# RMS statistic of the projection: half of the sum over features moved from TensorE to GpSimd

## The chip, the cores and the metric

The kernel runs as one program on the eight cores of one Trainium2 chip. The cores work on different query rows and exchange nothing. The metric is the device time of the slowest core in microseconds; several executions of the kernel are summed up by their median.

## What is computed

The reference is one transformer layer over 16384 tokens of 1024 features: an RMS norm, a projection to queries, keys, values and gates, three kinds of sparse attention and a sliding-window attention, an output projection, and an MLP. What matters here is its first step alone, the norm and the key and value products that use it:

```
y = xf * lax.rsqrt(jnp.mean(xf * xf, axis=-1, keepdims=True) + RMS_EPS)
u = (y * g.astype(jnp.float32)).astype(x.dtype)
... = jnp.split(u @ w_in[l], IN_OFFSETS, axis=-1)
```

Every core computes keys and values of all 16384 tokens, so this step is done in full on each core.

## The kernel before

The kernel has four stages with a barrier of all engines behind each (`end_stage`): `stage_a`, the projection; `stage_c`, the rest of the queries and the compressed keys; `stage_d`, the attention, ordered by a planner (`AttnPlan`) that has no part in the projection; and `stage_ef`, gates, output projection and MLP. The change touches `stage_a` alone. Its order is written out by hand, one function per engine (`pool`, `sp`, `act`, `dve`, `pe`), with semaphores between them; every engine runs its instructions in the order in which they stand.

**Blocks.** `stage_a` goes through 32 blocks (`tb`) of 512 tokens. Features lie on partitions: 1024 features are eight feature tiles (`kc`) of 128, so a block is a tile of 128 x 8 x 512 fp32, 2 MB. Two such tiles, `xt` (`xq` in the rows), are used in turn; even blocks use the first, odd blocks the second.

**Loads.** SP's queue (`load`, line 447) brings a block in two halves of four feature tiles. The halves of block `tb` wait until VectorE has normalised the same halves of block `tb - 2` (lines 445 and 446). Between the loads SP's queue stores the results of earlier blocks.

**Statistic.** ScalarE squares each half into `sq`, bf16 (`square`, line 509). `sq` is the memory of `WQ[1]`, a weight that is loaded behind the last block, and stands as WQ in the rows. There is one `sq` for all blocks. TensorE multiplies each of the eight feature tiles of `sq` with a matrix of ones and adds them up in `p_st` (`stat`, line 606): this sums the squares over all features and spreads the sum over all partitions. The first four products wait for the first square, the last four for the second. ScalarE turns the sum into the inverse root, `rs`, by a logarithm and an exponential (`root`, lines 516 and 518).

**Normalisation.** VectorE computes `uT = xt * gain * rs` in eight instructions, one per feature tile, from two operands in SBUF and one column of gains (`normed`, line 553; `uT` stands as uTw in the rows).

**Products.** TensorE works off a block in this order: `p_kcn` (line 626), whose eight products follow the normalisation tile by tile; then the statistic of the NEXT block; then `p_vcn` and `p_ks` (line 626), `p_w` (line 636), in odd blocks a second product into `p_kcn` (line 641), and the value products `p_v` (line 655). Even blocks have narrower `p_w` and `p_v` than odd ones, so the work repeats in pairs of blocks. ScalarE evicts `p_kcn` and `p_vcn` (line 534) and then squares the block after the next; VectorE evicts the others.

**GpSimd** has little to do here (`pool`, lines 412 to 438): it writes constants, issues the weight loads of the stage, copies for each pair of blocks two small columns of flags into a store tile (lines 427 and 428) once the stores of two pairs before are out, and issues casting DMAs of later weights and tables: the first half of w_Q behind pair 7 (line 430), tables behind pairs 8 to 13 (lines 433 and 436), the second half of w_Q once the last statistic is done (line 438).

Of the kernel before, what the change touches and what calls it, by code (L numbers as in the profile page):

```python
# [9 lines left out]
ALU = mybir.AluOpType  # L10
# [216 lines left out]
def build():  # L227
    nc = bass.Bass("TRN2", target_bir_lowering=False)
    PE, DVE, ACT, POOL, SP = nc.tensor, nc.vector, nc.scalar, nc.gpsimd, nc.sync
# [57 lines left out]
    def sem(name):  # L287
        return root.enter_context(nc.semaphore(name))
# [12 lines left out]
    with root:  # L301
        sb, ps_ = maker(root)
        ones = sb("ones", [128, 128], BF16)
# [66 lines left out]
        def stage_a():  # L370
# [6 lines left out]
            sq = WQ[1]  # L377
# [6 lines left out]
            p_st, p_kcn, p_vcn, p_ks, p_w, p_v0 = (psA(n) for n in ("p_st", "p_kcn", "p_vcn", "p_ks", "p_w", "p_v0"))  # L384
            p_v1 = psA("p_v1", [128, 2, 512])
            p_qa = [p_st, p_ks, p_vcn, p_kcn]
            NB = 32

            def group(i, tb):


                if i == 0:
                    return 2 * (tb // 4) + 1, tb // 4, tb % 4
                m = (tb + 2) // 4
                return 2 * m, m, tb - max(0, 4 * m - 2)
# [3 lines left out]

            wk_in, wv_in, ww_in, hv_sem = sem("wk_in"), sem("wv_in"), sem("ww_in"), sem("hv_in")  # L400
            xt_in = [[sem(f"xt{i}{h}_in") for h in range(2)] for i in range(2)]
            squared, stat_done, ln_done, rs_done, u_done = sem("a_squared"), sem("a_stat"), sem("a_ln"), sem("a_rs"), sem("a_u")
            kcn_mm, vcn_mm, ks_mm, v_mm = sem("a_kcn_mm"), sem("a_vcn_mm"), sem("a_ks_mm"), sem("a_v_mm")
            kw_mm, k2_mm = sem("a_kw_mm"), sem("a_k2_mm")
# [4 lines left out]
            own_out = [sem("own0_out"), sem("own1_out")]  # L409

            def pool():
                POOL.memset(ones[:], 1.0).then_inc(init_done, 1)
                POOL.memset(epst[:], EPS).then_inc(init_done, 1)
                POOL.dma_start(out=WK[:], in_=w_K.ap()).then_inc(wk_in, 16)
                POOL.memset(VA[:, :, :, 64:65], 1.0).then_inc(init_done, 1)
                POOL.wait_ge(xt_in[0][1], 16)
                POOL.dma_start(out=WW[:], in_=w_W.ap()).then_inc(ww_in, 16)
                POOL.dma_start(out=WV[:], in_=w_V.ap()).then_inc(wv_in, 16)
                POOL.memset(VCf[:], 0.0).then_inc(init_done, 1)
                POOL.wait_ge(init_done, 4)  # L420
                POOL.memset(VC[:, :, :, 64:65], 1.0).then_inc(init_done, 1)
                POOL.wait_ge(hv_sem, 16)
                for j in range(16):
                    b = j % 2
                    if j >= 2:
                        POOL.wait_ge(own_out[b], 32 * (j // 2))
                    POOL.tensor_copy(vst[b][:, 0:5, :, 64], hvs[:, j, :].unsqueeze(2).broadcast_to([128, 5, 2])).then_inc(hv_done, 1)
                    POOL.tensor_copy(vst[b][:, 5:7, :, 64], hvs[:, j, 3:5].unsqueeze(2).broadcast_to([128, 2, 2])).then_inc(hv_done, 1)
                    if j == 7:
                        POOL.dma_start(out=WQ[0][:], in_=w_Q.ap()[:, 0:512].rearrange("(kc p) n -> p kc n", p=128)).then_inc(wq_in[0], 16)  # L430
                    if j in (8, 9):
                        src_d, dst_d = ((nt_win, ntw_d), (nt_swa, nta_d))[j - 8]
                        POOL.dma_start(out=dst_d.ap(), in_=src_d.ap()).then_inc(tab_cast, 16)
                    if j in (10, 11, 12, 13):
                        cut = slice(2 * (j - 10), 2 * (j - 10) + 2)
                        POOL.dma_start(out=nts_d.ap()[:, cut], in_=nt_sel.ap()[:, cut]).then_inc(tab_cast, 16)
                POOL.wait_ge(stat_done, 2 * NB)
                POOL.dma_start(out=WQ[1][:], in_=w_Q.ap()[:, 512:1024].rearrange("(kc p) n -> p kc n", p=128)).then_inc(wq_in[1], 16)

            def sp():  # L440
# [61 lines left out]
            def act():  # L502
                def square(tb):
                    s = tb % 2
                    for h in range(2):
                        ACT.wait_ge(xt_in[s][h], 16 * (tb // 2 + 1))
                        if tb:
                            ACT.wait_ge(stat_done, 2 * (tb - 1) + h + 1)
                        ACT.activation(sq[:, 4 * h:4 * h + 4, :], xt[s][:, 4 * h:4 * h + 4, :], AF.Square).then_inc(squared, 1)  # L509

                def root(tb):
                    s = tb % 2
                    ACT.wait_ge(stat_done, 2 * tb + 2)
                    if tb >= 2:
                        ACT.wait_ge(u_done, 8 * (tb - 1))
                    ACT.activation(rs[s][:], p_st[:], AF.Ln, scale=1.0 / D, bias=epst[:, 0:1]).then_inc(ln_done, 1)  # L516
                    ACT.wait_ge(ln_done, tb + 1)
                    ACT.activation(rs[s][:], rs[s][:], AF.Exp, scale=-0.5).then_inc(rs_done, 1)  # L518

                ACT.preload_act_table_set("natural_log_exp_and_others")  # L520
                square(0)
                ACT.wait_ge(init_done, 2)
                root(0)
                square(1)
                for tb in range(NB):
                    s = tb % 2
                    if tb + 1 < NB:
                        root(tb + 1)
                    for i, (pp, mm_done) in enumerate(((p_kcn, kcn_mm), (p_vcn, vcn_mm))):
                        ACT.wait_ge(mm_done, tb + 1)  # L530
                        use, _, place = group(i, tb)
                        if place == 0 and use >= 3:
                            ACT.wait_ge(stg_out[use % 3], 16 * (use // 3))
                        ACT.activation(stg[use % 3][:, :, 32 * place:32 * place + 32], pp[:].rearrange("p (n r) -> p r n", r=16),
                                       AF.Copy).then_inc(stg_done, 1)
                    if tb + 2 < NB:
                        square(tb + 2)
                for n in range(0, NQA, 2):
                    ACT.wait_ge(q_mm, n + 1)
                    ACT.activation(qst[n], p_qa[n][:], AF.Copy, scale=SCALE).then_inc(q_copied[0], 1)  # L540
# [57 lines left out]

            def pe():
                def stat(tb):  # L600
                    for h in range(2):
                        PE.wait_ge(squared, 2 * tb + h + 1)
                        if tb and h == 0:
                            PE.wait_ge(ln_done, tb)
                        for kc in range(4 * h, 4 * h + 4):
                            mm = PE.matmul(p_st[:], ones[:], sq[:, kc, :], start=(kc == 0), stop=(kc == 7))  # L606
                        mm.then_inc(stat_done, 1)

                PE.wait_ge(init_done, 1)
                stat(0)  # L610
                PE.wait_ge(wk_in, 16)
                for tb in range(NB):
                    s = tb % 2
                    j = tb // 2
                    u = uT[s]
                    for i, (pp, mm_done) in enumerate(((p_kcn, kcn_mm), (p_vcn, vcn_mm), (p_ks, ks_mm))):
# [6 lines left out]
                        for kc in range(8):  # L623
                            if i == 0:
                                PE.wait_ge(u_done, 8 * tb + kc + 1)
                            mm = PE.matmul(pp[:], WK[:, kc, 128 * i:128 * i + 128], u[:, :, kc, :], start=(kc == 0), stop=(kc == 7))  # L626
# [8 lines left out]
                    for kc in range(8):  # L635
                        mm = PE.matmul(p_w[:, 0:512 - 128 * t0], WW[:, kc, 0:128], u[:, t0:4, kc, :], start=(kc == 0), stop=(kc == 7))
                    mm.then_inc(kw_mm, 1)
                    if s == 1:
                        PE.wait_ge(stg_done, 2 * tb + 1)
                        for kc in range(8):  # L640
                            mm = PE.matmul(p_kcn[:, 0:256], WW[:, kc, 128:256], u[:, 2:4, kc, :], start=(kc == 0), stop=(kc == 7))
# [6 lines left out]
                    for t4 in range(4):  # L648
# [5 lines left out]
                        for kc in range(8):  # L654
                            mm = PE.matmul(pv, u[:, t4, kc, :], WV[:, kc, 0:w], start=(kc == 0), stop=(kc == 7))  # L655
# [10 lines left out]
            with es:  # L666
                pool()
                sp()
                act()
                dve()  # L670
                pe()
                end_stage()
# [998 lines left out]
        with esP:  # L1671
            with esQ:
                stage_a()
                stage_c()
            stage_d()
# [105 lines left out]
```

## Time and profile before

| | |
|---|---|
| median of 3 runs | 2676.4 us (2673.2 to 2681.0) |
| the profiled execution, its own time | 2683.3 us |
| its span, first to last instruction of the slowest core (core 5) | 2681.7 us |
| spans of the eight cores | 2667.4 to 2681.7 us |
| TensorE matmul busy | 2391.8 us (89%) |
| ScalarE, VectorE busy | 1693.6 us (63%), 900.8 us (34%) |
| GpSimd busy | 135.4 us (5%) |
| mean granted TensorE clock of core 5 | 0.985 |

Rows of a timeline give the start, the duration, the engine, the line of the kernel, the operation with its output and input, and, in square brackets, how long the engine had been idle before it and what ended that. PE is TensorE, ACT ScalarE, DVE VectorE, POOL GpSimd, and SPq the queue of DMA issues of SyncE; a row of SPq lasts as long as the issue (x2: from the first to the second of two), not as long as the transfer. Rows of the chain give the start, the duration and the instruction that everything behind it waited for. Matmuls overlap one another, so a duration of one is longer than the distance to the next.

### The profile page before, as it was taken

How to read it: one execution, taken by the hardware profiler on the slowest of the kernel's cores; microseconds unless marked ns; L12 is line 12 of the kernel's file. 1: busy time of each engine (PE TensorE's matmuls, PEld its weight loads, DVE VectorE, ACT ScalarE, POOL GpSimd, SP SyncE). 2: the span in 40 equal slices, each digit the busy share in tenths (PEclk: the TensorE clock that was granted, in tenths of full speed). 3: DMA queues.
4: the chain of work that ended last, by engine and by line, in shares of the span. 5: the costliest groups of instructions: out<-in, count | busy, mean ns of one | idle time of the engine just before them, and what ended most of it. 6: DMA issues, size and time to landing. Idle time of an engine off the chain costs nothing.

```text
span 2681.7 us, 63580 instructions; the slowest of 8 cores (2667.4 to 2681.7 us)
## 1 busy us (share of the span) xinstructions
PE 2391.8 (89%) x23856; PEld 1609.4 (60%) x23856; DVE 900.8 (34%) x2191; ACT 1693.6 (63%) x1892; POOL 135.4 (5%) x242
## 2 busy tenths in 40 slices
PE   6999999888888888888888888888779979999998
PEld 3555554345555555555555555555568868888887
DVE  4777672056333322231221111120015542332222
ACT  4554441167888889999999998999724433332232
POOL 0000002500000000000000000000000000000000
PEclk9999999999999999999999999999989999999999
DMA  8899978822222221222221222111173352111100
GB/s 225 249 257 251 258 215 195 157 57 57 43 44 41 38 41 26 44 39 29 42 42 27 39 30 30 21 21 64 44 229 95 111 180 87 37 44 49 33 17 33
DMA packets 164741, 237.56 MB, mean 89 GB/s; under 512 B 63680, under 2 KB 137536, under 8 KB 155072
## 3 DMA queue, kind: packets, MB, share of 16 engines
q1 hardware_dynamic: 134096, 169.46, 22.0%
q0 software_dynamic: 30208, 63.86, 13.9%
q8 instruction: 204, 3.34, 0.5%
q14 instruction: 89, 0.73, 0.1%
q10 hardware_dynamic: 144, 0.16, 0.0%
HBM read 222.78 MB, written 73.20 MB: 110 GB/s over the span
## 4 chain that ended last, share of the span: by engine, by line
PE 57%; ACT 25%; issue 7%; DMA 5%; DVE 4%; ACTq 1%; POOL 1%; SPq 0%; DVEq 0%; POOLq 0%
ACT PT L1028 23%; PE psS L1076 10%; PE pG L1464 6%; PE pZ L1487 4%; PE pU L1487 4%; PE psS L1078 4%; PE pG L1378 4%; PE p_v L655 3%; PE pU L1464 3%; PE psO L1093 2%; DMA xq<-xb 2%; PE pZ L1403 2%; PE p_vcn L626 2%; PE p_st L606 2%; PE p_ks L626 2%
## 5 line engine op out<-in xcount | busy, mean ns | idle before, releaser
L1028 ACT ACTIVATE PT<-psS 128x1024 bf16<-128x1024 f32 (+1 forms) x1216 | 1168.8, 1010 | 129.5 <-PE psS L1078 87.6
L1076 PE MATMUL psS<-QA,KT 127*128 127x512 bf16 (+1 forms) x2176 | 666.8, 378 | 144.7 <-ACT PT L1028 105.1
L1093 PEld LDWEIGHTS psO<-VAf,PT 128*128 128x128 bf16 x8704 | 410.0, 97 | 261.3 <-issue 7.4
L1093 PE MATMUL psO<-VAf,PT 128*128 128x65 bf16 x8704 | 442.7, 193 | 0.7 <-ACT PT L1028 0.6
L1212 DVE COPY OT<-psO 128x260 f32<-128x260 f32 x128 | 54.8, 428 | 860.8 <-PE psO L1093 857.4
L1076 PEld LDWEIGHTS psS<-QA,KT 127*128 127x128 bf16 (+1 forms) x2176 | 148.4, 96 | 237.5 <-issue 219.9
L553 DVE SCALAR_TENSOR_TENSOR uTw<-xq,gn,rs 128x512 bf16<-128x512 f32 x256 | 172.5, 745 | 115.6 <-ACT rs L518 115.6
L509 ACT ACTIVATE WQ<-xq 128x2048 bf16<-128x2048 f32 x64 | 121.0, 1910 | 74.8 <-DMA xq<-xb 74.8
L1653 DVE TENSOR_TENSOR GH<-yT 128x512 bf16<-128x512 bf16 x128 | 54.3, 424 | 316.5 <-ACT yT L1569 316.5
L1464 PE MATMUL pG<-u,W1m 128*128 128x256 bf16 x1376 | 158.5, 273 | 0.0
L1078 PE MATMUL psS<-uTw,ident 128*128 128x512 bf16 x384 | 146.4, 381 | 0.0
L1464 PEld LDWEIGHTS pG<-u,W1m 128*128 128x128 bf16 x1376 | 134.6, 98 | 15.6
L1487 PE MATMUL pZ<-GH,KT 128*128 128x256 bf16 x1024 | 114.4, 273 | 0.0
L1487 PE MATMUL pU<-GH,KT 128*128 128x256 bf16 x1024 | 114.4, 273 | 0.0
L655 PE MATMUL p_v<-WV,uTw 128*128 128x128 bf16 (+3 forms) x1024 | 111.5, 267 | 0.0
L1497 ACT ACTIVATE GH<-pG 128x512 bf16<-128x512 f32 x64 | 38.2, 597 | 112.1 <-PE pG L1378 111.9
L1487 PEld LDWEIGHTS pZ<-GH,KT 128*128 128x128 bf16 x1024 | 100.2, 98 | 11.6
L1487 PEld LDWEIGHTS pU<-GH,KT 128*128 128x128 bf16 x1024 | 100.2, 98 | 11.6
L1569 ACT ACTIVATE yT<-pG 128x512 bf16<-128x512 f32 x86 | 51.3, 596 | 84.0 <-PE pG L1464 80.7
L516 ACT ACTIVATE rs<-p_st,epst 128x512 f32<-128x512 f32 x32 | 22.0, 687 | 124.7 <-PE p_st L606 124.7
L655 PEld LDWEIGHTS p_v<-WV,uTw 128*128 128x128 bf16 x1024 | 83.4, 98 | 19.8
L1601 DVE TENSOR_TENSOR tE<-pU,GH 128x512 f32<-128x512 f32 x64 | 44.0, 688 | 144.6 <-PE pU L1390 144.4
(222 smaller groups left out, 2893.2 us busy)
## 6 DMA issues: line engine op xcount, KB each, us to landing
xq<-xb SPq DMA_DIRECT2D x64, 1024.0 KB, 9.0
w_d<-w_m POOLq DMA_DIRECT2D x64, 256.0 KB, 4.1
xoE<-xT_own SPq DMA_DIRECT2D x8, 1024.0 KB, 6.9
W1m<-w_d POOLq DMA_DIRECT2D x2, 4096.0 KB, 25.7
ht_d<-xoE SPq DMA_DIRECT2D x8, 1024.0 KB, 7.4
KT<-w_d POOLq DMA_DIRECT2D x2, 4096.0 KB, 16.0
QA<-qn_d SPq DMA_DIRECT2D x88, 64.0 KB, 3.0
xoE<-ht_d SPq DMA_DIRECT2D x5, 1024.0 KB, 6.2
```

The lines of the kernel that those rows point to most:

```text
L509: ACT.activation(sq[:, 4 * h:4 * h + 4, :], xt[s][:, 4 * h:4 * h + 4, :], AF.Square).then_inc(squared, 1)
L553: DVE.scalar_tensor_tensor(uT[s][:, :, kc, :], xt[s][:, kc, :].rearrange("p (t n) -> p t n", t=4), gn[:, 0, kc:kc + 1], rs[s][:].rearrange ...
L626: mm = PE.matmul(pp[:], WK[:, kc, 128 * i:128 * i + 128], u[:, :, kc, :], start=(kc == 0), stop=(kc == 7))
L655: mm = PE.matmul(pv, u[:, t4, kc, :], WV[:, kc, 0:w], start=(kc == 0), stop=(kc == 7))
L1028: ACT.activation(probs(q), psS[q % 2][:, 0:pair.width, :].rearrange("p a c -> p (a c)"), AF.Exp).then_inc(exp_done, 1)
L1076: mm = PE.matmul(psS[q % 2][:, h2, :], lhsT, rhs, start=True, stop=not biased)
L1078: mm = PE.matmul(psS[q % 2][:, h2, :], ident[:], bias, start=False, stop=True)
L1093: mm = PE.matmul(psO[ps.bank][:, 65 * h:65 * h + 65], pr[:, h2 * 512 + 128 * h:h2 * 512 + 128 * h + 128], v, start=(pair.start and h2 == 0 ...
L1212: DVE.tensor_copy(OT[ps.no % NOT][:].rearrange("p h e -> p (h e)"), psO[ps.bank][:, 0:260]).then_inc(evacuated, 1)
L1378: mm = PE.matmul(pG[n % 2][:, a, :], Wg[:, kc, a, fc * 128:(fc + 1) * 128], uE[eb % 2][:, :, kc, :], start=(kc == 0), stop=(kc == 7))
L1464: mm = PE.matmul(pH[n % 3][:, b, :], W1m[:, kc, hc * 128:(hc + 1) * 128], u2[:, kc, :], start=(kc == 0), stop=(kc == 7))
L1487: mm = PE.matmul(pF[m % 2][:, b, :], W2m[m // 2][:, hc, c0:c0 + 128], hid[:, hc, :], start=(hc == 0), stop=(hc == 31))
```

## The change

GpSimd adds feature tiles 4 to 7 of the squares onto tiles 0 to 3, in place and in bf16, in two instructions per block (tiles 4 and 5 onto 0 and 1, tiles 6 and 7 onto 2 and 3), each 128 partitions x 1024 elements. Both stand behind one wait for both squares of the block. TensorE then multiplies four tiles with the ones instead of eight: the first two products wait for the first add, the last two for the second. `stat_done` now counts once per block. On GpSimd's queue the adds of blocks 0 and 1 stand ahead of the first flag copies, and those of blocks 2j + 2 and 2j + 3 between the flag copies of pair j and the DMAs that are issued with them.

```diff
             def pool():
+                def add_halves(tb):
+                    POOL.wait_ge(squared, 2 * tb + 2)
+                    for a in range(2):
+                        lo, hi = sq[:, 2 * a:2 * a + 2, :], sq[:, 2 * a + 4:2 * a + 6, :]
+                        POOL.tensor_tensor(lo, lo, hi, ALU.add).then_inc(summed, 1)
...
                 POOL.dma_start(out=WV[:], in_=w_V.ap()).then_inc(wv_in, 16)
+                add_halves(0)
                 POOL.memset(VCf[:], 0.0).then_inc(init_done, 1)
+                add_halves(1)
...
                     POOL.tensor_copy(vst[b][:, 5:7, :, 64], hvs[:, j, 3:5].unsqueeze(2).broadcast_to([128, 2, 2])).then_inc(hv_done, 1)
+                    for tb in (2 * j + 2, 2 * j + 3):
+                        if tb < NB:
+                            add_halves(tb)
                     if j == 7:
...
-                POOL.wait_ge(stat_done, 2 * NB)
+                POOL.wait_ge(stat_done, NB)
...
                         if tb:
-                            ACT.wait_ge(stat_done, 2 * (tb - 1) + h + 1)
+                            ACT.wait_ge(stat_done, tb)
                         ACT.activation(sq[:, 4 * h:4 * h + 4, :], xt[s][:, 4 * h:4 * h + 4, :], AF.Square).then_inc(squared, 1)
 
                 def root(tb):
                     s = tb % 2
-                    ACT.wait_ge(stat_done, 2 * tb + 2)
+                    ACT.wait_ge(stat_done, tb + 1)
...
                 def stat(tb):
-                    for h in range(2):
-                        PE.wait_ge(squared, 2 * tb + h + 1)
-                        if tb and h == 0:
-                            PE.wait_ge(ln_done, tb)
-                        for kc in range(4 * h, 4 * h + 4):
-                            mm = PE.matmul(p_st[:], ones[:], sq[:, kc, :], start=(kc == 0), stop=(kc == 7))
-                        mm.then_inc(stat_done, 1)
+                    if tb:
+                        PE.wait_ge(ln_done, tb)
+                    for kc in range(4):
+                        if kc % 2 == 0:
+                            PE.wait_ge(summed, 2 * tb + kc // 2 + 1)
+                        mm = PE.matmul(p_st[:], ones[:], sq[:, kc, :], start=(kc == 0), stop=(kc == 3))
+                    mm.then_inc(stat_done, 1)
```

## Rows read from the trace of the kernel before

**Rows 1.** Windows: us, busy us by engine, granted clock, DMA share, GB/s
```profile
46.00:189.00 143.00, 143.00 (x927) 81.96 (x925) 106.04 (x196) 71.87 (x73) 6.99 (x13) 1.00 0.87 244
189.00:330.00 141.00, 134.82 (x841) 75.33 (x839) 96.08 (x178) 66.63 (x67) 6.91 (x15) 0.96 0.97 254
330.00:389.00 59.00, 59.00 (x387) 33.89 (x385) 43.39 (x81) 29.77 (x32) 3.08 (x7) 1.00 0.80 241
```

**Rows 2.** The chain that ended last, value products: start us, us, what
```profile
47.98 4.43 PE p_v L655 x32
...
189.13 4.43 PE p_v L655 x32
...
329.80 2.21 PE p_v L655 x32
```

**Rows 3.** The chain in one pair of blocks, statistics of blocks 11 and 12
```profile
148.24 1.73 PE p_st L606 x8
...
157.81 1.74 PE p_st L606 x8
```

**Rows 4.** Timeline, 140 to 178 us: start, us, engine, line, operation [idle before, releaser]
```profile
140.64 2.98 SPq L447 DMA_DIRECT2D xq<-xb  x2
...
154.68 1.91 ACT L509 ACTIVATE WQ<-xq 128x2048 bf16<-128x2048 f32 x1 [0.38 <-DMA xq<-xb]
154.72 2.98 SPq L447 DMA_DIRECT2D xq<-xb  x2
...
161.35 5.39 DVE L553 SCALAR_TENSOR_TENSOR uTw<-xq,gn,rs 128x512 bf16<-128x512 f32 x8 [1.56 <-ACT rs L518]
...
164.17 2.98 SPq L447 DMA_DIRECT2D xq<-xb  x2
...
165.57 1.91 ACT L509 ACTIVATE WQ<-xq 128x2048 bf16<-128x2048 f32 x1 [1.68 <-DMA xq<-xb]
```

**Rows 5.** Groups of GpSimd by line and shape, memsets: busy us, mean ns
```profile
L940 POOL MEMSET Mtok<- 128x640 bf16 x2 | 1.2, 626 | 0.0
...
L419 POOL MEMSET VCf<- 128x1040 bf16 x1 | 1.0, 992 | 0.0
```

**Rows 6.** Timeline, GpSimd's casts beside VectorE, 133 to 135 and 156 to 158
```profile
132.36 1.41 DVE L553 SCALAR_TENSOR_TENSOR uTw<-xq,gn,rs 128x512 bf16<-128x512 f32 x2
...
133.76 0.20 POOL L428 CAST vst<-hvs 128x4 bf16<-128x4 f32 x1
...
155.22 2.07 DVE L553 SCALAR_TENSOR_TENSOR uTw<-xq,gn,rs 128x512 bf16<-128x512 f32 x3
...
156.62 0.73 POOL L428 CAST vst<-hvs 128x4 bf16<-128x4 f32 x1
```

**Rows 7.** The chain at the start: statistic of block 0, square of block 2
```profile
19.68 1.88 PE p_st L606 x4
...
38.85 1.92 ACT WQ L509
```

**Rows 8.** Timeline, 262 to 306 us: loads, second squares, blocks 22 and 24
```profile
264.30 2.98 SPq L447 DMA_DIRECT2D xq<-xb  x2
...
279.79 1.91 ACT L509 ACTIVATE WQ<-xq 128x2048 bf16<-128x2048 f32 x1 [1.13 <-DMA xq<-xb]
...
287.82 2.98 SPq L447 DMA_DIRECT2D xq<-xb  x2
...
304.71 1.91 ACT L509 ACTIVATE WQ<-xq 128x2048 bf16<-128x2048 f32 x1 [1.20 <-DMA xq<-xb]
```

**Rows 9.** Timeline of TensorE, 296 to 332 us: pauses and what follows them
```profile
306.76 1.02 PE L606 MATMUL p_st<-WQ,ones 128*128 128x512 bf16 x4 [0.89 <-ACT WQ L509]
307.62 1.89 PE L626 MATMUL p_vcn<-uTw,WKw 128*128 128x512 bf16 x8
...
323.19 1.02 PE L606 MATMUL p_st<-WQ,ones 128*128 128x512 bf16 x4 [2.34 <-ACT WQ L509]
324.05 3.48 PE L626 MATMUL p_vcn<-uTw,WKw 128*128 128x512 bf16 x8
```

More of the change, by code:

```diff
@@ L401, in stage_a @@
             xt_in = [[sem(f"xt{i}{h}_in") for h in range(2)] for i in range(2)]
+            summed = sem("a_summed")
             squared, stat_done, ln_done, rs_done, u_done = sem("a_squared"), sem("a_stat"), sem("a_ln"), sem("a_rs"), sem("a_u")
```

## The prediction

> **What bounds the projection now.** I read the stage in three steps. First the busy time in three stretches [rows 1]: the projection is the first stage, and between 46 and 189 us TensorE is busy without a gap at full granted clock, while the 16 DMA engines have a share of 0.87. From 189 to 330 us DMA has 0.97 and TensorE has lost 6.2 us. So TensorE sets the pace outside the middle, and DMA is close behind it everywhere. Second the chain that ended last [rows 2]: the value products of block 1 (47.98) and block 13 (189.13) are six pairs of blocks apart, 141.15 / 6 = 23.53 us a pair; from block 13 to block 24 (329.80) 5.5 pairs take 140.67, that is 25.58 each. I call the first pace clean; it holds for 9.5 pairs (6 before 189.13, 3.5 after 329.80). Third the chain inside one pair [rows 3]: it is all TensorE, and the sixteen products of the statistic take 1.73 + 1.74 = 3.47 us of the 23.53. Half of them are to go: TensorE's own work falls to 21.79 a pair, and 1.74 x 15 = 26 us are what could be won at most.
>
> **The loop that stands behind TensorE.** A block's x buffer is loaded, squared, used for the statistic, normalised, and loaded again two blocks later; this loop has to fit into one pair too. I measure it from the end of the statistic, S. For block 11 S is 149.97 and for block 12 159.55 [rows 3]; the normalisation of block 12 starts 1.80 later at 161.35 and lasts 5.39 [rows 4], so it ends 7.2 after S. The second half's load leaves SP's queue 0.4 after the end of the normalisation (164.17 + 2.98 against 166.74) [rows 4]. From there to the start of the second square is L. For block 13 L is 165.57 - 157.70 = 7.87, for block 12 it is 154.68 - 143.62 = 11.06 [rows 4]; both squares waited for DMA, so L is the real landing. Then 1.91 for the square, some 0.1 for the signal and 0.87 for the last four products. Before: 10.5 + L = 18.4 (odd blocks) and 21.6 (even), both under 23.53. The statistic of block 12 could have begun at 156.6 and began at 157.81 [rows 3], behind TensorE's products of the block before. The slack of the even loop is only some 1.9 us, and the change lays two adds into it.
>
> **The add, priced.** No row has GpSimd adding two tensors. Its memsets are the nearest work: 1040 elements a partition take 992 ns, 640 take 626 ns [rows 5], that is 0.915 ns an element and 0.04 us fixed. An add of 1024 elements writes as much and reads twice as much. Lower end: reads cost nothing beside the write, 0.98 us. Upper end: two reads and a write all in turn, 2.85 us. If the two reads take turns and the write lies beside them, 1.9 us. I take 2.3, between this and the upper end, since the memset row, the nearest, shows only the cheapest third of the work. The Trainium skill (GPSIMD Engine Reference, section 3.1, Elementwise) gives 4497 ns for an add of 2048 fp32 elements; an estimate from it is 2.25 us for 1024, and the sum below would be some 2 us smaller by it; no run here shows it yet.
>
> **The change, part by part.**
> - Four products fewer per block: -1.74 us a pair on TensorE, which counts only where TensorE is last.
> - Two adds per block. Neither may begin before both squares are done (POOL waits for both), so 2 x 2.3 + 0.1 stand between the second square and the last two products (0.45). The loop becomes 7.2 + 0.4 + L + 1.9 + 4.7 + 0.45 = 14.65 + L: 22.5 for odd blocks, 25.7 for even ones. The even loop now exceeds both 23.53 and 21.79.
> - What L does then: the even load lands late because the odd one issued before it is still landing beside it (the odd load, issued when the other buffer has landed, takes 7.87). For every microsecond that the loop outgrows the old pair, that neighbour is a microsecond further out of the way; I take this off L. Then P = 25.7 - (P - 23.53), P = 24.6, or +1.1 a pair; 9.5 pairs: **+10.5 us**.
> - The wait sits in TensorE's in-order queue: the statistic of the next block stands ahead of this block's v and selection-key products, and these are held with it. TensorE then pauses 24.6 - 21.8 = 2.8 us a pair. ScalarE's root waits for the statistic as before, and the evictions behind it too; they are in the loop already.
> - ScalarE's squares now wait for the whole statistic of the block before. ScalarE's own order has the root of that block ahead of them, so that costs nothing.
> - GpSimd and VectorE: the casts of GpSimd took 0.73 us where VectorE was normalising and 0.20 us where it was not [rows 6]; I read this as GpSimd waiting for an instruction of VectorE to end. At the forecast pace successive S lie alternately 13.1 apart (TensorE's own work there: 23.53 - 9.58 - 0.87) and 11.5; the adds begin 5.2 before S and the normalisation of the block before ends 7.2 after its S, so they overlap by 0.9 us in every other block: one instruction of VectorE, up to one add (2.3) on the odd loop: 22.5 + 2.3 = 24.8, about the even one. I add nothing; the other end is a rival.
> - The start: block 0's last four products took 1.88 us at 19.68, two take half; its adds come on top: 4.7 - 0.94 = +3.8 [rows 7]. Block 2 is late too (its second square at 38.85 ends just ahead of its products) [rows 7]: 4.7 - 0.43 = +4.3. Together **+8.1 us**, paid once.
> - The middle stretch: L was 279.79 - 267.28 = 12.51 for block 22 and 304.71 - 290.80 = 13.91 for block 24 [rows 8]. The loop is 27.2 and 28.6; with the same relief against 25.58, P is 26.4 and 27.1, on average +1.14: 5.5 pairs, **+6.3 us**.
> - POOL's queue: behind the adds now stand the small casts of the next pair and the weight and table DMAs. The first cast of w_Q moves from behind the copies of pair 7 to behind the adds of block 17, about a pair of blocks later, the table casts likewise. Both are first read behind the last block. Their traffic moves from a DMA share of 0.97 towards one of 0.80 [rows 1]; I count that as nothing, at best the 6.2 us that TensorE lost there. POOL's wait for the stores of two pairs before stays ahead of need by most of a pair. SP's queue issues the same loads in the same order. The stages behind the projection keep their work.
>
> **Sum.** 10.5 + 8.1 + 6.3 = 25 us slower. The profiled execution took 2683.3 us and would take 2708; it stands 6.9 above the median of the runs, 2676.4, so on the median **2701 us**, +0.9%.
>
> **Rivals.**
> - *The adds and the normalisation exclude each other* (slower still). For: [rows 6] shows GpSimd held; the spacing of S was 9.58 in every other block [rows 3], which would make the overlap 2.8 us and let both adds fall into the normalisation. Each holds VectorE for 2.3, the loop grows by 4.6, half of it relieved by L: +2.3 a pair more, (1.1 + 2.3) x 15 + 8.1 + 4.6 = +64: 2740. Against: the longer pair moves them apart. It decides where successive S lie under 12.4 apart. The Trainium skill (SBUF — State Buffer, section Who interferes with whom) says that a VectorE instruction with two SBUF inputs and a GpSimd instruction that reads SBUF block each other for a whole instruction; the casts' 0.73 agrees for one direction, the other is not seen before the change.
> - *The adds fit* (faster). At 0.98 us the even loop is 12.0 + L = 23.1, about TensorE's old pace; with L between the two measured values, 9.5, it is 21.5 and TensorE's 21.79 decides. Between these, 22.5: -1.0 x 9.5 = -9.5; the middle can give 3% of its 140.7 at most, I take -2; the start costs 2 x 1.4: 2668. With TensorE as the bound in all clean pairs: -16.5 - 4.2 + 2.8, 2658. It decides with L = 10.5 at 10.05 + 2T + 10.5 = 23.53: at an add under 1.5 us. Against: that is hardly more than the write alone.
> - *Cancelled.* At 2.3 us, if the even load lands like the odd one, both loops are 22.5: -1.0 x 9.5 + 8.1 = -1.4 and nothing in the middle: 2675. The 11.06 of block 12 is the one even landing that I could measure in the clean stretch; other even squares did not wait.
>
> **Chances.** Forecast 0.50, exclusion 0.18, cancelled 0.19, faster 0.13. A measurement of this kernel tells some 0.3%, 8 us, from no change: slower 0.68, same 0.19, faster 0.13. With an add at the upper end the forecast grows by 0.55 x 15 + 2.2 = 10 us, to 2711; with an add of 1.9 it shrinks by 8. Its own range is 2686 to 2720, with L a microsecond either way as well. Over the cases the range is 2662 to 2737: it leaves out the lowest of the faster case and half of the exclusion.
>
> **What would show it.** The adds as a group on POOL at 2 to 2.6 us, none overlapping the next; the statistic's products waiting for POOL, in two pauses (before its first and its third product); 24.6 us between value products of every second block; normalisation of 5.4 us, or up to 8 where an add hits it; later loads. TensorE's clock: after a pause of 0.89 the next eight took 1.89 us as ever; after one of 2.34 eight took 3.48 [rows 9]. I expect such slow spells behind some pauses, covered by the 2.8 us that TensorE has to spare; behind every statistic they would make its own work 21.8 + 2 x 1.6 = 25.0 a pair, 0.4 above the forecast pace. Wrong it is if an add takes under 1.5 us, if loads land under 8 us in every block, or if the pair keeps 23.5 with TensorE waiting for nothing.

## The result and the profile after

The changed kernel takes 2722.7 us (median), the kernel before 2676.0: a ratio of 1.0171 (95% interval 1.0151 to 1.0191), 46.7 us slower. The forecast was 2701, 25 slower. The profiled executions stand 2721.3 against 2683.3. Some executions of every kernel are lengthened by a lower granted clock on one half of the chip; the times below are of the executions without that, while the ratios and their intervals also hold some that are lengthened a little.

The loss lies in the projection. The value products of blocks 1, 3, 13 and 23 in the chain that ended last:

```profile
56.84 4.43 PE p_v L667 x32
...
81.81 4.43 PE p_v L667 x32
...
216.23 4.43 PE p_v L667 x32
...
350.19 4.43 PE p_v L667 x32
```

Before, block 1 stood at 47.98 and block 13 at 189.13 [rows 2]; block 29 stood at 388.57 in the same view and stands at 429.43 now. The start is 8.9 us later, the six pairs from block 1 to 13 take 159.4 instead of 141.2 (+18.2), the eight pairs to block 29 take 213.2 instead of 199.4 (+13.8). The last products of the projection end at 454.8 instead of 414.8, 40.0 later. That is all by which these two executions differ (spans of 2719.7 and 2681.7 us); the rest of the kernel is 2 us shorter. It is less than 46.7 because the profiled execution of the kernel before stands 7 us above its median.

The adds, as a group of instructions of GpSimd, and the waits that the changed kernel has between 46 and 430 us (engine and line, what it waited for: us in total, times, longest):

```profile
L417 POOL TENSOR_TENSOR WQ<-WQ 128x1024 bf16<-128x1024 bf16 x64 | 148.7, 2342 | 257.0 <-ACT WQ L521 257.0
```

```profile
PE p_st L618 <- POOL WQ L417: 25.3, 20, 1.6
...
PE p_kcn L638 <- DVE uTw L565: 18.8, 11, 1.7
...
ACT WQ L521 <- DMA xq<-xb: 3.2, 2, 2.4
```

One load stands in the chain behind block 1:

```profile
258.84 11.47 DMA xq<-xb
```

An add takes 2.34 us on average, where 2.3 was forecast. TensorE waits for the adds 20 times, and for VectorE's normalisation 11 times. ScalarE's squares wait for a load twice in all, 3.2 us; the kernel before has 58.7 us in 26 such waits in the same view. So the loads, on which the forecast built its loop, are late in one place of the middle stretch (258.84) and in none of the first. The median load lands 6.6 us behind its issue, before it was 9.0 (last group of the page).

What is late stands in the chain inside a pair (start, us, engine, what):

```profile
114.49 0.88 PE p_st L618 x4
...
117.77 3.72 ACT WQ L521 x2
...
121.63 5.11 POOL WQ L417 x2
...
126.87 0.72 PE p_st L618 x2
127.59 3.29 PE p_vcn L638 x8
...
135.20 4.43 PE p_v L667 x32
...
141.35 0.88 PE p_st L618 x4
```

From the end of the odd statistic (115.37) to the end of the even one (127.59) everything is in series: root, evictions (together 2.4), two squares, two adds, the last two products, 12.2 us. In the kernel before the same spacing was 9.58 [rows 3]. Behind it TensorE is last again, but its eight `p_vcn` products take 3.29 instead of 1.73: the spacing back is 14.6 instead of the 13.1 of the forecast. From 135.20 the pattern repeats; the value products before these stand at 108.33, so a pair takes 26.87, against 23.53 before. The pair from 56.84 to 81.81 goes through the same chain (two adds of 4.90 together) but without the slow products, its eight `p_vcn` at 75.76 take 1.73: it takes 24.97. So in the changed kernel itself the series alone makes the pair some 25 us, and the slow products add the rest to 26.87.

In other pairs the same length comes about differently (timeline, 150 to 200 us):

```profile
171.03 7.25 DVE L565 SCALAR_TENSOR_TENSOR uTw<-xq,gn,rs 128x512 bf16<-128x512 f32 x8 [2.58 <-ACT rs L530]
...
175.36 4.89 POOL L417 TENSOR_TENSOR WQ<-WQ 128x1024 bf16<-128x1024 bf16 x2 [9.01 <-ACT WQ L521]
...
178.42 0.38 PE L638 MATMUL p_kcn<-uTw,WKw 128*128 128x512 bf16 x1 [1.71 <-DVE uTw L565]
...
182.79 7.25 DVE L565 SCALAR_TENSOR_TENSOR uTw<-xq,gn,rs 128x512 bf16<-128x512 f32 x8 [2.00 <-ACT rs L530]
...
192.67 1.89 PE L638 MATMUL p_kcn<-uTw,WKw 128*128 128x512 bf16 x8 [1.20 <-DVE kst L590]
```

Eight normalisations back to back took 5.39 before [rows 4]; here, where an add begins among them, they take 7.25. Not every such add does this: those at 82.26, 121.63, 148.50 and 336.61 begin inside a normalisation that still takes 5.39, and there the two adds are the longer ones, 4.75 to 5.1 instead of 4.19: here it is GpSimd that waits. At 178.42 the last `p_kcn` product of an odd block waits 1.71 for the normalisation, at 192.67 the first one of an even block waits for an eviction that VectorE could only do after a long normalisation. Between these, from the odd statistic at 168.22 to the next at 194.55, both normalisations take 7.25, TensorE's clock is granted in full (1.00) and no products are slow: 26.33.

### The profile page after: what moved, and what is told of

Read it like the earlier page. It is cut to its first block, busy times and chain, and to the rows that moved or that the text cites. A ratio compares the mean times of both kernels' runs of the same rounds, so it can differ in the third digit from the quotient of the medians.

```text
span 2719.7 us, 63420 instructions; the slowest of 8 cores (2694.7 to 2719.7 us)
## 1 busy us (share of the span) xinstructions
PE 2382.2 (88%) x23728; PEld 1599.1 (59%) x23728; DVE 934.2 (34%) x2191; ACT 1690.8 (62%) x1892; POOL 275.4 (10%) x306
## 4 chain that ended last, share of the span: by engine, by line
PE 50%; ACT 28%; issue 8%; DVE 6%; DMA 4%; POOL 3%; ACTq 1%; DVEq 0%; SPq 0%; POOLq 0%
ACT PT L1040 23%; PE psS L1088 9%; PE pG L1476 6%; PE pZ L1499 4%; PE pU L1499 4%; PE psS L1090 4%; PE pG L1390 4%; POOL WQ L417 3%; PE pU L1476 3%; PE pZ L1415 2%; PE psO L1105 2%; ACT WQ L521 2%; PE p_v L667 2%; DVE uTw L565 2%; ACT PC L1040 2%
## 5 line engine op out<-in xcount | busy, mean ns | idle before, releaser
L565 DVE SCALAR_TENSOR_TENSOR uTw<-xq,gn,rs 128x512 bf16<-128x512 f32 x256 | 206.0, 877 | 114.3 <-ACT rs L530 114.3
L417 POOL TENSOR_TENSOR WQ<-WQ 128x1024 bf16<-128x1024 bf16 x64 | 148.7, 2342 | 257.0 <-ACT WQ L521 257.0
L958 POOL DMA_DIRECT2D w_d<-w_m x64 | 34.1, 532 | 769.4 <-PE psO L1105 769.4
## 6 DMA issues: line engine op xcount, KB each, us to landing
KT<-w_d POOLq DMA_DIRECT2D x2, 4096.0 KB, 13.8
```

The lines of the kernel that those rows point to most:

```text
L417: POOL.tensor_tensor(lo, lo, hi, ALU.add).then_inc(summed, 1)
L565: DVE.scalar_tensor_tensor(uT[s][:, :, kc, :], xt[s][:, kc, :].rearrange("p (t n) -> p t n", t=4), gn[:, 0, kc:kc + 1], rs[s][:].rearrange ...
```

## The experiments

Three theories were tried against each other: **series** (squares, adds and statistic stand behind one another in the short spacing), **exclusion** (an add and a normalising instruction of VectorE hold each other), and **clock** (the slow products behind TensorE's pauses). The fourth, the load loop, is the prediction's own.

| kernel | time, us | ratio to before | us a pair |
|---|---|---|---|
| before | 2676 | 1 | 23.53 |
| changed | 2723 | 1.0171 (1.0151 to 1.0191) | 26.87 |
| no adds, four products | 2658 to 2662 | 0.9980 (0.9914 to 1.0045) | 21.80 |
| idle multiplications, eight products | 2696 to 2704 | 1.0078 (1.0047 to 1.0109) | 25.17 |
| folding each half | 2769 and 2784 | | 29.6 |
| pauses filled | 2718 and 2724 | 1.0173 (1.0065 to 1.028) | 26.5 |
| adds behind the normalisation | 2728 to 2733 | 1.0200 (1.0184 to 1.0215) | 27.16 |
| half adds | 2672 to 2678 | 1.0015 (0.999 to 1.0039) | 23.26 |
| odd blocks only | 2677 to 2684 | 1.0019 (1.0006 to 1.0033) | 22.67 |
| idle memsets | 2675 and 2676 | | 23.53 |
| adds behind the normalisation, pauses filled | 2706 to 2713 | 1.0110 (1.0046 to 1.0174) | 25.48 |

**No adds, four products.** What the saving is worth by itself; the edit is shown against the changed kernel.

```diff
...
-                add_halves(0)
...
-                add_halves(1)
...
-                            PE.wait_ge(summed, 2 * tb + kc // 2 + 1)
+                            PE.wait_ge(squared, 2 * tb + 2)
...
```

> Leaves out GpSimd's adds and with them the upper four feature tiles of the sum (four products of tiles 0 to 3, which still wait for both squares). All theories have TensorE's own work at 21.8 us a pair here and nothing in front of the statistic. If TensorE alone sets the pace: about 26 us under the kernel before, 2650. If the load loop or DMA stands close behind it: half of that or less, 2662 to 2676. Anything above 2680 would mean that the four products themselves, or the coarser waits of ScalarE, cost time, and that the adds are not the cause.

Measured: 2658 to 2662 (three executions), 14 to 18 us under the kernel before and between the two expectations. In the clean stretch the chain is all TensorE again:

```profile
47.33 4.43 PE p_v L655 x32
...
178.14 4.43 PE p_v L655 x32
```

130.81 us for six pairs, 21.80 each, the 21.79 of the forecast. In the middle stretch TensorE is idle for 12 of 141 us at a DMA share of 0.94; before it was 6.2 [rows 1]:

```profile
189.00:330.00 141.00, 128.64 (x831) 74.39 (x841) 102.30 (x190) 69.19 (x69) 6.91 (x18) 0.98 0.94 265
```

So of the 26 us that the products can give some ten do not arrive, six of them lost in the middle where the loads are late, and in the clean stretch the four products and the coarser waits cost nothing. The whole loss of the change, 46.7 + 16 = some 63 us against this kernel, comes with the adds.

**Idle multiplications.** The kernel before (the edit is against it), with GpSimd's work at the same moment, for which nobody waits.

```diff
+                def idle(tb):
+                    POOL.wait_ge(squared, 2 * tb + 2)
+                    for a in range(2):
+                        POOL.wait_ge(spare_done, 2 * tb + a + 1)
+                        lo = VCf[:, 0:1024].rearrange("p (t n) -> p t n", t=2)
+                        POOL.tensor_tensor(lo, lo, lo, ALU.mult).then_inc(spare_done, 1)
...
```

> The kernel before with two GpSimd multiplications per block of the same size and at the same moment as the adds, in place on a tile that holds zeros and ones, so that nothing changes and nobody waits for them; eight products as before. Series theory (the adds cost because the squares, the adds and the statistic stand behind one another): 2676 to 2690, with normalisations lengthened by about 1.9 us where they overlap. Port theory (GpSimd and VectorE holding each other is most of the loss): at least 2705. Load theory of the prediction: 2676, as no load waits for them.

Measured: 1.0078, between the numbers of series and port theory. One pair in its timeline, and two value products of its chain:

```profile
85.20 7.03 DVE L567 SCALAR_TENSOR_TENSOR uTw<-xq,gn,rs 128x512 bf16<-128x512 f32 x8 [3.45 <-ACT rs L532]
...
89.61 2.08 POOL L419 TENSOR_TENSOR VCf<-VCf 128x1024 bf16<-128x1024 bf16 x1 [9.02 <-ACT WQ L523]
...
92.38 0.38 PE L640 MATMUL p_kcn<-uTw,WKw 128*128 128x512 bf16 x1 [1.49 <-DVE uTw L567]
...
96.30 5.39 DVE L567 SCALAR_TENSOR_TENSOR uTw<-xq,gn,rs 128x512 bf16<-128x512 f32 x8 [1.56 <-ACT rs L532]
```

```profile
75.38 4.43 PE p_v L669 x32
...
100.55 4.43 PE p_v L669 x32
```

The normalisation of the odd block takes 7.03 and the last `p_kcn` product waits 1.49 for it; that of the even block meets no multiplication and takes 5.39. A pair takes 25.17: +1.64, the same as the stretch of the normalisation (7.03 - 5.39). In some other pairs the even block is met as well. The exclusion alone, with no wait on GpSimd anywhere, costs some 20 us.

**Folding each half.** The first add moves beside the second square, so that only one add stands in series.

```diff
-                    POOL.wait_ge(squared, 2 * tb + 2)
                     for a in range(2):
-                        lo, hi = sq[:, 2 * a:2 * a + 2, :], sq[:, 2 * a + 4:2 * a + 6, :]
+                        POOL.wait_ge(squared, 2 * tb + a + 1)
+                        lo, hi = sq[:, 4 * a:4 * a + 2, :], sq[:, 4 * a + 2:4 * a + 4, :]
...
-                        mm = PE.matmul(p_st[:], ones[:], sq[:, kc, :], start=(kc == 0), stop=(kc == 3))
+                        mm = PE.matmul(p_st[:], ones[:], sq[:, kc + kc // 2 * 2, :], start=(kc == 0), stop=(kc == 3))
```

> The changed kernel with other partners: tiles 2 and 3 are added onto 0 and 1 after the first square, tiles 6 and 7 onto 4 and 5 after the second; products of tiles 0, 1, 4, 5. One add of 2.3 us stands behind the second square instead of two. Series theory: the spacing from an odd to an even statistic falls from 12.1 by up to 2.3 us, pauses of TensorE get too short for the slow clock, pair near 23.5, time 2672 to 2695. Port theory: the first add now falls into the middle of every normalisation, no gain: 2710 to 2735. Load theory of the prediction: loop 12.35 + L, 2676 to 2688.

Measured: 2769 and 2784, far above all expectations; the series theory by itself falls here. Timeline and two value products, three pairs apart:

```profile
164.26 9.12 DVE L565 SCALAR_TENSOR_TENSOR uTw<-xq,gn,rs 128x512 bf16<-128x512 f32 x8 [4.97 <-ACT rs L530]
...
166.80 4.71 POOL L417 TENSOR_TENSOR WQ<-WQ 128x1024 bf16<-128x1024 bf16 x2 [11.57 <-ACT WQ L521]
...
172.20 1.91 PE L638 MATMUL p_kcn<-uTw,WKw 128*128 128x512 bf16 x3 [2.15 <-DVE uTw L565]
```

```profile
244.59 4.43 PE p_v L667 x32
...
333.36 4.43 PE p_v L667 x32
```

Now both adds begin inside the normalisation, which takes 9.12 = 5.39 + 2 x 1.87: each of the two pushes VectorE back by 1.87 us, a little less than its own length. `p_kcn` waits for it, and so do the evictions behind the normalisation. (333.36 - 244.59) / 3 = 29.6 a pair.

**Pauses filled.** Useless products keep TensorE at work where it pauses.

```diff
+                            if tb and tb % 2 == 0:
+                                if kc == 0:
+                                    PE.wait_ge(stg_done, 2 * (tb - 2) + 2)
+                                for _ in range(6 - kc):
+                                    PE.matmul(p_vcn[:], WK[:, 0, 0:128], uT[1][:, :, 0, :], start=True, stop=True)
                             PE.wait_ge(summed, 2 * tb + kc // 2 + 1)
```

> The changed kernel with six useless products (into p_vcn, overwritten afterwards) in front of the first wait and four in front of the second wait of every even block's statistic, the one at which TensorE pauses. If the slow products behind the pause are what the forecast lacked (3.1 to 3.3 us in place of 1.7 for eight): 2700 to 2708. If the clock has no part in it: 2722, or more, as the products themselves take 2.2 us of a pause of some 3.

Measured: 2718 and 2724, no gain. The granted clock did what it should (windows: us, busy us of PE, PEld, DVE, ACT, POOL, granted clock, DMA share, GB/s); the changed kernel first, then this one with its chain:

```profile
108.00:216.00 108.00, 94.95 (x580) 51.95 (x578) 76.36 (x131) 47.72 (x49) 38.84 (x25) 0.94 0.72 226
```

```profile
108.00:217.00 109.00, 98.55 (x629) 55.71 (x628) 83.90 (x132) 48.74 (x50) 39.91 (x24) 1.00 0.69 220
```

```profile
164.09 4.43 PE p_v L672 x32
...
182.56 0.86 PE p_vcn L621 x4
...
217.09 4.43 PE p_v L672 x32
```

0.94 became 1.00, that is 2.4 GHz throughout, yet two pairs take 53.0, 26.5 each: three of the four normalisations in them were now 7.25 long and took the place of the slow products. `p_kcn`, and with it the useless products behind it, is late there, so that some of these (182.56) stand in the chain and cost time themselves. With the exclusion still there, full clock alone gains nothing; what the slow products cost can't be read from this kernel.

**Adds behind the normalisation.** No add can meet VectorE's normalisation.

```diff
                     POOL.wait_ge(squared, 2 * tb + 2)
+                    if tb:
+                        POOL.wait_ge(u_done, 8 * tb)
```

> The changed kernel whose adds also wait until the block before has been normalised, so that no add can meet VectorE's two-operand instructions. Exclusion theory (each add inside a normalisation costs VectorE 1.6 to 1.9 us, in both spacings): normalisations all 5.4 us, adds 2.1 us; the spacing from an odd to an even statistic is 7.2 + 0.1 + 4.2 + 0.6 = 12.1, the other 13.1 as TensorE alone needs, pair 25.2: 2698 to 2706. With slow products behind the pause 26.8: 2715 to 2722. Series theory: no better than the changed kernel, 2720 or more, since the adds only start later.

Measured: 2728 to 2733, a little slower than the changed kernel.

```profile
152.69 4.19 POOL L419 TENSOR_TENSOR WQ<-WQ 128x1024 bf16<-128x1024 bf16 x2 [9.85 <-DVE uTw L567]
...
154.95 0.59 PE L620 MATMUL p_st<-WQ,ones 128*128 128x512 bf16 x2 [1.88 <-POOL WQ L419]
...
157.02 0.69 PE L620 MATMUL p_st<-WQ,ones 128*128 128x512 bf16 x2 [1.48 <-POOL WQ L419]
...
157.50 3.53 PE L640 MATMUL p_vcn<-uTw,WKw 128*128 128x512 bf16 x8
...
159.51 5.39 DVE L567 SCALAR_TENSOR_TENSOR uTw<-xq,gn,rs 128x512 bf16<-128x512 f32 x8 [4.46 <-ACT rs L532]
```

```profile
83.89 4.43 PE p_v L669 x32
...
111.04 4.43 PE p_v L669 x32
```

All normalisations take 5.39 and both adds together 4.19, so the holding is gone. But the adds now begin later, TensorE pauses twice (1.88 and 1.48) and the next eight products take 3.53: 27.16 a pair, some 0.4 above the slow-clock value that was expected. The time is the one named for the series theory (2720 or more).

**Both at once**, adds behind the normalisation and pauses filled: the two edits above together.

```diff
                     POOL.wait_ge(squared, 2 * tb + 2)
+                    if tb:
+                        POOL.wait_ge(u_done, 8 * tb)
...
+                                for _ in range(6 - kc):
+                                    PE.matmul(p_vcn[:], WK[:, 0, 0:128], uT[1][:, :, 0, :], start=True, stop=True)
```

> Both at once: adds only behind the normalisation of the block before, and ten useless products in the two pauses of every even block's statistic. No hold of VectorE and no slow products are left, only the order squares, normalisation, adds, statistic: spacings 12.1 and 13.1, pair 25.2 to 25.5 against 27.16 with the slow products: 2700 to 2708. If the slow products were only filling a pause that something else sets (then another wait takes their place): 2720 to 2730. If adds without any hold and without slow products cost nothing: 2676 or less.

Measured, on core 3 (value products; the window's columns as above):

```profile
57.03 4.43 PE p_v L674 x32
...
107.98 4.43 PE p_v L674 x32
...
122.47 4.21 POOL WQ L419 x2
```

```profile
108.00:235.00 127.00, 121.01 (x769) 67.18 (x768) 86.44 (x160) 58.50 (x61) 43.34 (x30) 1.00 0.73 236
```

(107.98 - 57.03) / 2 = 25.48 a pair at a granted clock of 1.00, and 2706 to 2713, from within the first expectation to 5 us above it. So with the holding away, the slow products do cost: 27.16 - 25.48 = 1.68 a pair. And with both away the order that is left costs 25.48 - 21.80 = 3.68 a pair against the kernel without adds: more than the 1.74 that the products give. It is not the changed kernel's own order: the adds at 122.47 wait for a normalisation that ends at 122.33, while the squares were done at 121.13. From the statistic that ends at 115.01 to the next (127.41) that makes 12.4 us; in the changed kernel's pair without slow products it was 11.9.

**Half adds.**

```diff
-                        lo, hi = sq[:, 2 * a:2 * a + 2, :], sq[:, 2 * a + 4:2 * a + 6, :]
+                        lo, hi = sq[:, 2 * a:2 * a + 1, :], sq[:, 2 * a + 4:2 * a + 5, :]
```

> The changed kernel with adds of one tile instead of two (512 elements); leaves tiles 5 and 7 out of the sum. An add takes 1.0 to 1.2 us. Exclusion and series theories together: the odd-to-even spacing falls by about 2 us to 10, holds of VectorE are half as long, no slow products: pair 23.3, 2672 to 2690. If the loss were a fixed cost of an instruction on GpSimd or of the hand-over between engines, it would stay: 2705 or more.

Measured: 1.0015 (0.999 to 1.0039), no difference from the kernel before; (120.62 - 74.11) / 2 = 23.26 a pair, as expected. Durations here (ns, least, median, most) and of the full adds that meet no normalisation:

```profile
74.11 4.43 PE p_v L667 x32
...
120.62 4.43 PE p_v L667 x32
```

```profile
L417 POOL TENSOR_TENSOR WQ<-WQ x64: 1141/1152/2061, 19.3 to 383.9; 128x512 bf16<-128x512 bf16 x64
```

```profile
L419 POOL TENSOR_TENSOR WQ<-WQ x64: 2103/2116/2124, 20.1 to 436.8; 128x1024 bf16<-128x1024 bf16 x64
```

Two full adds a block are 2 x 0.96 longer, and the pair is 3.6 longer: the loss comes with the length of the adds and is not a fixed price of the hand-over. The 3.6 is not made of the adds' own length alone, though: with half adds the normalisations between 60 and 220 us all take 5.39, so that VectorE is not held, and no `p_vcn` there is slow.

**Odd blocks only.** The adds stand where TensorE needs its statistic late, behind the normalisation; even blocks keep eight products.

```diff
                     POOL.wait_ge(squared, 2 * tb + 2)
+                    POOL.wait_ge(u_done, 8 * tb)
...
-                    for tb in (2 * j + 2, 2 * j + 3):
-                        if tb < NB:
-                            add_halves(tb)
+                    if 2 * j + 3 < NB:
+                        add_halves(2 * j + 3)
...
+                    n = 4 if tb % 2 else 8
...
```

> Adds in odd blocks alone, whose statistic stands in the long spacing, and only behind the normalisation of the block before; even blocks take eight products as in the kernel before. Exclusion theory: adds run from 7.3 to 11.6 us behind the even statistic, the odd statistic needs them at 12.2, no hold, no pause; TensorE has 0.87 us a pair less: pair 22.7, 2664 to 2672, a little faster than the kernel before. If GpSimd's adds cost time in any place (memory, queue): 2676 or more.

Measured: 1.0019 (1.0006 to 1.0033), at most a small loss where a small gain was expected. Its chain:

```profile
143.59 4.43 PE p_v L669 x32
...
166.26 4.43 PE p_v L669 x32
...
180.68 9.41 DMA xq<-xb
```

The pair is 166.26 - 143.59 = 22.67 where nothing else is late, as computed. But at 180.68 a load is: 9.41 of landing, then the square, then the adds, then the statistic. This is the load loop of the prediction, at last: with the adds behind the late square it binds in some pairs and takes the gain back. No version here that computes the whole sum beats the kernel before.

**Idle memsets.** Four memsets a block at the same moment, GpSimd writing and not reading; the edit is shown against the idle multiplications.

```diff
-                        POOL.tensor_tensor(lo, lo, lo, ALU.mult).then_inc(spare_done, 1)
+                        POOL.memset(VCf[:, 0:1024], 0.0).then_inc(spare_done, 1)
...
```

> As the kernel with idle multiplications, but with four memsets of 1024 elements per block at the same moment, about 4 us of GpSimd's time that only writes. If reading from SBUF is what excludes VectorE's two-operand instructions: normalisations stay at 5.4 us and the time at 2676 (2670 to 2682). If any GpSimd instruction of that length holds VectorE: normalisations of about 6.3 us and 2690 to 2705.

Measured: 2675 and 2676, as the kernel before. Groups of instructions in the projection:

```profile
L567 DVE SCALAR_TENSOR_TENSOR uTw<-xq,gn,rs 128x512 bf16<-128x512 f32 x240 | 161.7, 746 | 79.3 <-ACT rs L532 79.3
L418 POOL MEMSET VCf<- 128x1024 bf16 x120 | 114.1, 951 | 231.1 <-ACT WQ L523 220.2 <-POOL VCf L418 0.4
```

3.8 us of GpSimd per block leave VectorE's instruction at 746 ns, and a pair at 23.53. GpSimd's being busy does not hold VectorE; work that reads from SBUF did.

## Why the prediction held, and which of its steps did not

- **Direction and range.** Slower was forecast with 0.68; 2723 lies in the range (2662 to 2737), 3 us above the likeliest case's own (2686 to 2720). The term that was too small is the pair: +1.1 forecast in the clean stretch, +3.0 measured on average over its first six pairs (18.2 / 6), +3.3 in the pair shown. The loop that the forecast summed up is not the one that bound there, so that its direction came true was in part luck.
- **The add** at 2.3 us: 2.12 measured where no normalisation was met, 2.34 on average with the waits for VectorE in it. Right within 0.2; that 2.34 comes closer is chance. By the prediction's own scale (an add of 1.9 takes 8 us off) its estimate of 2.25 would take 1 us off the sum, not 2.
- **"The loop becomes 14.65 + L", and the relief of L.** Failed. With the pair longer the loads were in time (two waits, 3.2 us, both for the one block whose load stands in the chain), so no loop through the load bound the clean stretch: with the median landing of 6.6 us for L the forecast's loop is some 21.3, far under the pair. The loop that did goes through ScalarE's order, which the prediction named only to say that it costs nothing: squares begin 2.4 us after the statistic before, and 2.4 + 3.7 + 0.1 + 4.7 + 0.6 = 11.5 is longer than the old spacing of 9.58 by itself. That is the same 11.5 which the load loop happened to leave for that spacing, so the size 24.6 was about right for a wrong reason; the one pair that this order set alone took 24.97. The load loop did bind elsewhere, in the kernel with adds in odd blocks only.
- **"One instruction of VectorE ... I add nothing."** Failed. An add that begins inside a normalisation and does not itself wait costs VectorE 1.64 to 1.87 us, and the evictions behind the normalisation carry it into the next block's products. With eight products and no waits this alone is +1.64 a pair. The exclusion stood as a rival at 2740, with 0.18; the result lies between it and the forecast. The rule of the Trainium skill that stood there (SBUF — State Buffer, section Who interferes with whom) is borne out in both of its halves: the multiplications, which read, stretched normalisations to 7.03, the memsets, which only write, left VectorE's instructions at 746 ns and the pair at 23.53.
- **"Covered by the 2.8 us that TensorE has to spare."** Failed. The spare time lies in front of the statistic, the slow products behind it, in the spacing where TensorE itself is last. They add up: 1.68 a pair, shown by the kernel with both edits against that with the adds' wait alone.
- **The start,** +8.1: 8.9 measured. Right in size, but 7.4 of it stand ahead of block 1's `p_vcn` products (49.36 instead of 41.93 in the chain), and the rest is that these took 3.15 instead of 1.73, which the forecast did not count.
- **The middle stretch,** +6.3: the five pairs from block 13 to 23 take 26.79 each (350.19 - 216.23), 1.2 above the old 25.58, which is 6.7 for 5.5 pairs. Right in size, and again by another way: not late loads, of which one is left, but the same pair as elsewhere.
- **The four products** give 14 to 18 us where nothing is put in their place.

In the changed kernel holds and slow products are not simply added. Its own pairs take 24.97 with the series alone, 26.87 with slow products behind it, and 26.33 with two long normalisations and no slow products; taking one of the two away leaves the other (2718 and 2724, and 2728 to 2733). Only both together give 2706 to 2713. Why the products behind some pauses are slow and behind others not, and so how often each kind of pair comes, stays open.

## What to carry to other kernels

Moving work to an idle engine costs its latency wherever the result is awaited; here the squares, the adds and the statistic stood in one line inside a spacing of 9.6 us, and 4.2 us of adds did not fit, however idle GpSimd was. Look for every loop through the place, also the one through another engine's program order, and not only for the buffer that is reloaded; and ask which engine's operands the moved work shares. A cause taken away alone may show nothing when a second one gives the same length: take away both before calling either innocent.

## What the runs showed of the hardware

- An add of two bf16 tensors on GpSimd takes 1.15 us for 512 elements a partition and 2.12 for 1024: 1.88 ns an element, close to twice the memset's 0.915 [rows 5], as if the two reads took turns and the write cost nothing more, which no run tested.
- Two pauses of 1.9 and 1.5 us with two products between them were followed by eight products that took 3.5 us instead of 1.9 in the timeline, in the kernel with adds behind the normalisation; the granted clock was 0.93 to 0.96 through its projection. Before, a single pause of 0.89 was not followed by any [rows 9], and in the changed kernel neither were pauses of 1.71 and 1.15 between 71 and 75 us, where the clock stayed at 1.00.
- The holding goes in both directions: two adds of the changed kernel that meet a normalisation take 4.75 to 5.1 us, two that do not 4.19.
